# Ten convolved projection tiles of a streaming encoder: products of 512 and 256 columns, and a convolution that starts one tile later

### What is the reference?

```python
u = rmsnorm(h, norm_mix[l])
proj = u @ w_in[l]                       # (256, 2048) @ (2048, IN_COLS)
...
z, xbc, dt_raw = jnp.split(p, [SSM_INNER, SSM_INNER + SSM_CONV_DIM], axis=-1)
xbc = jax.nn.silu(causal_dwconv(xbc, conv_w, conv_b))   # SSM_CONV = 4 taps, SSM_CONV_DIM = 1280
```

### What does the change do?

The ten convolved tiles use `wide_product`. ScalarE copies the second half of the bank out (`conv_low`), VectorE adds the first half to it (`conv_sum`), and the sum is what the taps read. ScalarE makes the first tap from this sum, for tile n-1, after the cast of tile n+2 (`conv_first`); VectorE's other three taps follow for tile n-1 after the sum of tile n, and ScalarE's SiLU for tile n-2. The bank is free after the sum instead of after ScalarE's copy.

```diff
+            def conv_low(n):
+                wait_product(n)
+                a.mark(act.copy(convraw[:, n % RING, :], bank[n % 3][:, T:2 * T]), S("conv_low"))
+
             def conv_first(n):
                 c = n - N_XBC
-                wait_product(n)
-                if c >= RING:
-                    act.wait_ge(S("xbc_ready").sem, c - RING + 1)
-                a.mark(act.activation(convacc[:, n % RING, :], bank[n % 3][:, 0:T], ACT.Identity,
+                act.wait_ge(S("conv_summed").sem, c + 1)
+                a.mark(act.activation(convacc[:, n % RING, :], convraw[:, n % RING, :], ACT.Identity,
                                       scale=vecs[:, V_CW + 30 + c:V_CW + 31 + c], bias=vecs[:, V_CB + c:V_CB + c + 1]), S("conv_first"))
-                a.mark(act.copy(convraw[:, n % RING, :], bank[n % 3][:, 0:T]), S("tile_taken"))
...
-                conv_first(n)
                 if n > N_XBC:
+                    conv_first(n - 1)
+                conv_low(n)
+                if n > N_XBC + 1:
+                    conv_silu(n - 2)
+                if n == N_QKV - 1:
+                    conv_first(n)
                     conv_silu(n - 1)
             for n in range(N_QKV, N_QKV + 6):
                 split(n + 2)
...
+            def conv_sum(n):
+                dve.wait_ge(S("conv_low").sem, n - N_XBC + 1)
+                d.mark(dve.tensor_tensor(convraw[:, n % RING, :], bank[n % 3][:, 0:T], convraw[:, n % RING, :], ALU.add), S("conv_summed"))
+
             def conv_rest(n):
                 c = n - N_XBC
-                dve.wait_ge(S("tile_taken").sem, TAKEN_XBC + c + 1)
+                dve.wait_ge(S("conv_first").sem, c + 1)
...
-                conv_rest(n)
+                conv_sum(n)
+                if n > N_XBC:
+                    conv_rest(n - 1)
+                if n == N_QKV - 1:
+                    conv_rest(n)
                 if n == 24:
                     feature_scale("ckv", cq_raw[:, 4:6, :], 2, rtmp_b)
...
             def w_in_tile(n, mid=None):
-                if N_KRDT <= n - 3 < N_QKV:
-                    pe.wait_ge(S("tile_taken").sem, TAKEN_XBC + n - 3 - N_KRDT)
+                if n - 3 == N_KRDT:
+                    pe.wait_ge(S("tile_taken").sem, TAKEN_XBC)
+                elif N_XBC <= n - 3 < N_QKV:
+                    pe.wait_ge(S("conv_summed").sem, n - 3 - N_XBC + 1)
                 else:
                     pe.wait_ge(S("tile_summed").sem, summed(n - 3))
-                if n < N_QKV:
-                    ready(n)
-                    tile_product(n, n % 3, mid=mid)
-                else:
-                    wide_product(n, n % 3, mid=mid)
+                wide_product(n, n % 3, mid=mid)
```

More of the change, by code:

```diff
@@ L2009 @@
 TAKEN_XBC = 1
-TAKEN_U = TAKEN_XBC + 10
+TAKEN_U = TAKEN_XBC
 N_SSD = 27
```

### What did one profiled run look like?

One profiled execution on the slowest core, in us unless ns is written; L12 is line 12 of the kernel. 1 busy time (PEld: TensorE's weight loads), 2 busy tenths in 40 slices (PEclk: granted clock), 3 DMA queues, 4 the chain that ended last, 5 costly groups with the idle time before them and its releaser, 6 DMA issues.

```text
span 1175.4 us, 18189 instructions
## 1 busy us (share of the span) xinstructions
PE 1163.1 (99%) x6642; PEld 1020.4 (87%) x6642; DVE 890.8 (76%) x1244; ACT 658.4 (56%) x872; POOL 41.8 (4%) x41
## 2 busy tenths in 40 slices
PE   9999999999999999999999999999999999999997
PEld 8889998988888988888888888888888888888885
DVE  5885998787967678777787777777777777777777
ACT  6646665667645567454554555454555555455455
POOL 0000037200000000000000000000000000000000
PEclk9999999999999999999999999999999999999999
DMA  9867667534666546575757566575757566575751
GB/s 346 255 151 195 185 170 201 143 108 136 223 209 184 180 135 170 181 197 178 214 180 213 178 195 192 159 204 178 214 178 212 179 188 189 164 209 178 215 180 72
DMA packets 304084, 218.58 MB, mean 186 GB/s; under 512 B 11443, under 2 KB 264743, under 8 KB 303399
## 3 DMA queue, kind: packets, MB, share of 16 engines
q1 hardware_dynamic: 303718, 217.50, 63.3%
q10 hardware_dynamic: 320, 0.47, 0.1%
HBM read 215.84 MB, written 2.11 MB: 185 GB/s over the span
## 4 chain that ended last, share of the span: by engine, by line
PE 95%; DVE 2%; DMA 1%; ACT 1%; issue 0%; SPq 0%; DVEq 0%; ACTq 0%
PE bank L1469 33%; PE bank L1475 17%; PE bank L1441 10%; PE bank L1442 10%; PE bank L1443 10%; PE bank L1444 3%; PE bank L1446 3%; PE bank L1445 3%; PE bank L1560 1%; DMA raw<-in_cross_wkv_dram 1%; PE bank L1591 1%; PE bank L1498 1%; PE bank L1505 1%; PE bank L1503 1%; PE bank L1524 1%; DVE lo L858 1%
## 5 line engine op out<-in xcount | busy, mean ns | idle before, releaser
L858 DVE TENSOR_TENSOR lo<-raw,hi 128x2048 fp32r<-128x2048 f32 x195 | 446.6, 2291 | 115.0 <-ACT hi L429 105.8
L429 ACT CAST hi<-raw 128x2048 fp32r<-128x2048 f32 x194 | 369.9, 1912 | 100.0 <-PE bank L1443 96.2
L1469 PE MATMUL bank<-ux,hi 128*128 128x512 f32 x1696 | 406.2, 391 | 0.0
L1469 PEld LDWEIGHTS bank<-ux,hi 128*128 128x128 f32 x1696 | 312.3, 188 | 61.3 <-DVE arena L1368 0.2
L1475 PEld LDWEIGHTS bank<-ux,lo 128*128 128x128 f32 x1696 | 217.2, 191 | 8.9 <-issue 0.7
L1475 PE MATMUL bank<-ux,lo 128*128 128x256 f32 x1696 | 221.3, 283 | 0.0
L1441 PE MATMUL bank<-hi,ch 128*128 128x512 f32 x462 | 180.7, 391 | 0.0
L1442 PE MATMUL bank<-lo,ch 128*128 128x512 f32 x462 | 179.5, 389 | 0.0
L1443 PE MATMUL bank<-hi,cl 128*128 128x512 f32 x462 | 179.4, 388 | 0.0
L812 ACT COPY arena<-bank 128x256 f32<-128x256 f32 x88 | 32.8, 372 | 195.2 <-PE bank L1475 195.2
L1347 DVE SCALAR_TENSOR_TENSOR arena<-arena,vecs 128x255 f32<-128x255 f32 (+1 forms) x176 | 85.1, 484 | 24.4 <-DVE arena L1347 3.6
(11 more groups left out here) (264 smaller groups left out, 1031.7 us busy)
## 6 DMA issues: line engine op xcount, KB each, us to landing
raw<-in_ffn_w_up_dram SPq DMA_DIRECT2D x88, 1024.0 KB, 5.8
raw<-in_ffn_w_down_dram SPq DMA_DIRECT2D x44, 1024.0 KB, 5.0
raw<-in_w_in_dram SPq DMA_DIRECT2D x28, 1024.0 KB, 5.7
raw<-in_w_out_dram SPq DMA_DIRECT2D x16, 1024.0 KB, 5.0
raw<-in_cross_wkv_dram SPq DMA_DIRECT2D x7, 1024.0 KB, 10.3
arena<-in_x_dram SPq DMA_DIRECT2D x4, 1024.0 KB, 8.0
raw<-in_cross_wq_dram SPq DMA_DIRECT2D x4, 1024.0 KB, 5.3
raw<-in_cross_wo_dram SPq DMA_DIRECT2D x4, 1024.0 KB, 5.0
```

The lines of the kernel that those rows point to most:

```text
L429: a.mark(act.copy(hi[:, n % RING, :], raw[:, n % RING, :]), S("hi_ready"))
L858: d.mark(dve.tensor_tensor(lo[:, n % RING, :], raw[:, n % RING, :], hi[:, n % RING, :].bitcast(F32), ALU.subtract), S("lo_ready"))
L1469: pe.matmul(bank[b][:, :], hi[:, s, k * P:(k + 1) * P], ux[:, k, :, :].rearrange("p a b -> p (a b)"), start=(k == 0), stop=False)
```

### What were the times without the change?

| | before |
|---|---|
| median of 3 runs | 1176.13 us (1176.08 to 1177.65) |
| the profiled execution, its own time | 1177.37 us |
| its span | 1175.4 us |
| PE busy | 1163.1 us (99%), 6642 matmuls |
| DVE busy | 890.8 us (76%) |
| ACT busy | 658.4 us (56%) |
| cast of one tile (ACT, line 429), mean | 1912 ns |
| low half of one tile (DVE, line 858), mean | 2291 ns |

### What happened to the run time?

The edit hardly moved the run time (+0.33%).

| | before | after |
|---|---|---|
| median | 1176.25 us (7 runs, 1176.08 to 1177.65) | 1180.22 us (7 runs, 1179.77 to 1181.32) |
| ratio | | 1.0033, 95% interval 1.0024 to 1.0042 |
| span of the profiled execution | 1175.4 us | 1178.3 us |
| PE busy, matmuls | 1163.1 us, 6642 | 1162.2 us, 6482 |
| DVE busy | 890.8 us | 893.4 us |

A forecast was written before the change was run, and what follows sets the result against it. TensorE was taken to bound the kernel where the change acts. The products' -1.9 us and the wait's +4.7 us summed to +2.8 us, so 1178.9 us, range 1175.2 to 1181.0.

The forecast's parts named there:

- The products save little: TensorE, ten convolved tiles: 5.57 us per wide tile against 5.76 us, giving back 1.9 us though each has 16 products fewer.
- VectorE's additions make the SiLU late: End of the convolved stretch: VectorE, with almost no idle time left, finishes its taps later, putting the last SiLU at 169.7 us.
- The wait: TensorE before the four small products ahead of tile 26, which need the last SiLU: 4.7 us where it waited none.
- the end of the taps of tile 23: VectorE, behind the low half of tile 26: put at about 167.0 us, before ScalarE's SiLU, cast and last SiLU.
- 3.6 us of additions: VectorE in the convolved stretch: ten additions of 0.42 us, some overlapping, say 3.6 us of added work.
- 2 us regained from waits: VectorE in the first tiles, where a cast held it up: expected to regain about 2 us.
- Nothing behind gives it back: After TensorE's wait for the last SiLU: nothing behind has idle time to absorb the 4.7 us.

### Why was the prediction right, and which of its terms were not?

Forecast were 1178.9 us and most likely slower by over 0.2%; measured were 1180.22 us against 1176.25, ratio 1.0033. The main cause is the one forecast: VectorE has little idle time in the stretch of the ten convolved tiles (before, it waited 2.62 us in 60), the change gives it ten additions more, and so the last SiLU comes 1.60 us later while TensorE comes 1.93 us sooner; TensorE waits 3.53 us for it where it waited none. Behind that wait TensorE ran at half its clock for a while, which cost another 1.48 us in the profiled execution and was not forecast.

- **The products save little.** Forecast were 1.9 us in ten tiles, from 5.76 us for a tile of 48 products of 256 columns and 5.57 us for 16 of 512 and 16 of 256. TensorE was done with tile 25 1.93 us sooner, counted from the first of these tiles. A third fewer instructions is 3% less time, since a product of 512 columns costs almost two of 256.
- **VectorE's additions make the SiLU late.** Shown from both sides. Ten such additions alone, put into the kernel before, made TensorE wait 0.81 us and the kernel take 1177.9 us against 1176.4. With one tap of four left out of the changed kernel, which takes away more (0.5 us a tile) than the additions bring (0.34), the wait fell from 3.53 to 1.02 us and the kernel took 1176.03 us, level with before (1176.23).
- **The wait was put too long, 4.7 us instead of 3.53.** This is the first term that was mis-sized. The forecast put the end of the taps of tile 23 at about 167.0 us and added a SiLU, the cast of tile 27 and the last SiLU, 2.7 us, to come to 169.7; TensorE was to be there at 165.0. The taps were done at 165.6. Part of the miss is in the forecast itself, which does not work out its 167.0: by its own terms, 166.28 us for the last taps before, 3.6 us of additions and 2 us regained from waits, the last taps end at 167.9 and those of tile 23, 1.6 us earlier, at about 166.3. For the rest, the additions cost 3.4 us, VectorE regained 1.49 us from its waits and not 2, but instructions near the end that had run long before (2.53 us for a low half) ran in their usual time (2.29), 0.8 us in all. So the cast of tile 27, which ScalarE does before the last SiLU, was nearly over when the last taps ended at 167.23 us: it held the SiLU up for 0.5 us. With the SiLU put ahead of that cast the kernel still took 1179.3 us and TensorE still waited 3.38 us.
- **The clock was not counted.** This term was missing. Late in the idle 3.53 us the granted clock fell from 1.00 (2.4 GHz) to 0.50 (1.2 GHz), and the four products took 2.55 us instead of 1.30, tile 26 5.90 instead of 5.67: 1.48 us. With 14 products without use in the wait, the clock stayed at 1.00, these two took 1.33 and 5.67 us, and the kernel took 1178.45 us. With the last SiLU ahead of the cast, the profiled execution had 3.38 us of idle time and a clock of 1.00 behind it, and the four products took 1.30 us: the clock slows them, not the idle time as such. The Trainium skill, "TensorE: Matmul & The Clock Gate", section "Part 1: The HAM clock gate", says that the low clock is the default and that activity releases it, and gives this clock two levels; the rows agree with the two levels, 0.50 and 1.00.
- **The two errors cancel, and that is luck.** The wait was put 1.2 us too long and 1.48 us of slow clock were left out. By the profile the stretch lost 1.60 + 1.48 = 3.08 us, forecast were 2.8; so the sum was near, though only about half of the loss came the way that was forecast. By the medians the loss is 4.0 us.
- **Nothing behind gives it back.** As forecast: tile 27 starts 2.90 us later in the profiled execution, and the span is 2.9 us longer. With the four products moved behind tile 26, the kernel still took 1177.5 us: TensorE then waited 0.92 and 1.56 us in tile 28, again for VectorE.
- **Undoing the shift by one tile does not help.** Without it, with the wide products and the additions kept, the kernel took 1197.58 us, because VectorE and ScalarE then waited for each other in nearly every tile. Ten additions in the kernel before, without a shift, made the last taps 0.79 us later, where the whole change made them 1.13 us later; how much of the rest is the shift's is not shown.

Open: the medians differ by 4.0 us, the profiled executions by 2.9. The profiled execution of before is among the slowest of its kernel (1177.37 us), and the clock may stay low for longer in other executions of the changed one. The kernel with the ten additions alone and the one with a tap left out, whose clock did not fall at this place, also stand 0.7 us worse by their medians than by their profiles at tile 27, which points to the profiled execution of before; it is not shown.

### What carries over to other kernels?

TensorE's idle time names the bound only as long as the other engines have slack: where VectorE is full at the same place, work moved from TensorE to it buys a wait, and moving the wait elsewhere only shows VectorE's lag there. Before fusing products to fewer and wider ones, read the cost of both from start to start; here 16 fewer of 48 were worth 0.19 us a tile, and one addition, 0.34 us of VectorE's time, was the price. Where a wait of some microseconds on TensorE can't be avoided, look at the granted clock behind it, since the work that follows can pay for it once more: here 1.48 us, beside the 1.60 us by which the SiLU was late.

### What did the runs show of the hardware?

- A product of 512 columns, of operands rounded to fp32r, took (115.45 - 111.79) / 16 = 0.229 us from start to start, one of 256 columns (117.36 - 115.45) / 16 = 0.119 us: twice the columns, 1.9 times the time. By these two figures an instruction itself costs about 0.01 us, an estimate.
- About the same idle time does not always cost the clock: behind 3.53 us it was 0.50 in the profiled execution of the changed kernel, behind 3.38 us 1.00 in that of the kernel with the last SiLU ahead of the cast. Seven of the ten executions of that second kernel had a lower mean clock (0.996 or 0.997) than its profiled one (0.999); where in them it was low is not on record.
- In VectorE's rows ten additions with one operand in a bank took 0.42 us each, but the next row began 0.33 to 0.34 us behind the start: the ten cost 3.4 us, not 4.2.
